# An RWKV-7 and sparse-attention trunk on one core: k first, and v worked between the steps of the triangular inverses

## The chip, the core and the metric

The kernel runs on one core of a Trainium2 chip. The metric is the device time of one launch in microseconds (us). PE is TensorE, DVE is VectorE, ACT is ScalarE, POOL is GpSimd, and SP is the queue from which the DMAs are issued.

## The reference

Two residual layers on 256 tokens of 1024 features in float32, each followed by a squared-ReLU MLP: first RWKV-7 time mixing, then sparse attention. The change touches the time mixing alone:

```python
xr, xw, xk, xv, xa, xg = (x + dx * mu[i] for i in range(6))
r, k, v = xr @ W_r, xk @ W_k, xv @ W_v
w_log = -softplus(-(w0 + tanh(xw @ w1) @ w2)) - 0.5
decay = exp(-exp(w_log))
a = sigmoid(a0 + (xa @ a1) @ a2)
g = sigmoid(xg @ g1) @ g2
kk = heads(k * k_k);  kk = kk / max(norm(kk), 1e-12)
k = k * (1 + (a - 1) * k_a)
y = wkv7_scan(r, decay, k, v, -kk, kk * a)      # S = S diag(w) + (S a) b^T + v k^T ; y = S r
y = group_norm(y) * ln_w + ln_b
y = (y + sum(r * k * r_k) * v) * g
return y @ w_out
```

## The kernel before

Features lie on the 128 partitions (8 tiles), tokens on the free axis. A weight matrix comes in units of 4 feature tiles x 256 columns (512 KB); a ring of four slots holds them. Each unit is split for precision: ACT copies `raw` to `whi` (L1124), DVE writes `wlo` = `raw` - `whi` (L1530, `rest`, called by `ahead`), and PE takes three products (L454, `unit_mm`), 24 matmuls of 128x256. PE starts a unit only when its `wlo` is written (`lo_ready`), and SP loads into a slot only when `wlo` of the unit that lay there is written. The activations are split alike: `mix_pair` (L1553) writes two tiles of x + dx * mu, ACT writes their upper part `xh` (`upper`), DVE the lower part `xl` (`lower`, L1562).

The order on every engine is written out by hand. On PE: the transposes and shift (L485 to L487), `linear8` of r, then of k with the down and up projections of w and a between its units (`wa_down` L541, `wa_up` L552), `g_down` (L569), the head sums of k (`quarter_sums`, L516), and v, with `g_up` (L583, L584), `quarter_spread` (L525), the r k sums (L606) and the transposes of BK (L612) between its units. Then the transposes of v (L628), and the triangular inverses.

The inverses: 32 pairs of heads and chunks, in two rounds (`pair`) of two streams (`s`) of eight. A stream in a round goes through 11 PE steps, each of 32 matmuls of 64x64 (`lower_products` L661, `times` L670), and between them a copy by ACT (L1288), a masked product, transposes and sums by DVE (L1741, L1744, L1746, L1736, L1733) and two masked copies by POOL (L2136). `idle_products` (L678) are matmuls whose result nobody reads. All eight PSUM banks serve the inverses, four for each stream. Behind them come `g_products` (L647), which DVE masks (L1715), and the four chunks of the scan.

On DVE the mixes of all six inputs, the decays' running sums (L1654), and all products that make AR and BK (L1679 to L1697) are written between the `ahead` calls. POOL does nothing between its first memsets and v's last eviction; then the product of the r k sums and V (L2126), the two masked copies of each stream, a memset, and three products for the gate (L2148 to L2152).

## Time and profile before

| | us |
|---|---|
| median of 3 runs | 770.68 (769.3 to 771.34) |
| the profiled execution | 770.58 |
| its span, first to last instruction | 768.5 |

| engine | busy us | share of the span |
|---|---|---|
| PE | 740.7 | 96% |
| DVE | 520.1 | 68% |
| ACT | 379.2 | 49% |
| POOL | 70.5 | 9% |

Times in rows are counted from the span's start. The mean granted clock of TensorE was 0.993 of full speed. A busy share is a mean over stages: what matters for the change is the stretch from 17.7 us, where the first linear layer starts, to 178.8 us, where `g_products` starts.

### The profile page before, as it was taken

Reading aid. Unit: us, or ns where it says so; the run is one execution under the profiler, and the core shown is the slowest. Engines: PE = TensorE matmul, PEld = TensorE weight load, DVE = VectorE, ACT = ScalarE, POOL = GpSimd, SP = SyncE. Lnnn points to the kernel's source line nnn. Section 1 sums busy time; section 2 is a strip of 40 time slices with the busy share of each in tenths; the row PEclk is TensorE's granted clock in tenths of the full one; section 3 lists DMA queues with packets and bytes.
Section 4 is the critical chain, followed back from the end, with each engine's and each line's share of the span. In section 5 each row is a group of like instructions: output and inputs, shape, how many; then the busy total and the mean of one; then the engine's idle time right before and its main releaser. Section 6 shows DMA issues by size and latency. Waiting matters only on the chain.

```text
span 768.5 us, 18778 instructions
## 1 busy us (share of the span) xinstructions
PE 740.7 (96%) x7940; PEld 695.2 (90%) x7940; DVE 520.1 (68%) x742; ACT 379.2 (49%) x584; POOL 70.5 (9%) x50
## 2 busy tenths in 40 slices
PE   7999999998999999999999999988899999999997
PEld 6988888997879999999999989866589999999997
DVE  4896985677453788785555678687858887864441
ACT  6656453211443545544444435668866544543341
POOL 0000005190130000000000010024420000000000
PEclk9999999999999999999999999999999999999999
DMA  9854330000111589967666553500045666676551
GB/s 294 272 174 137 96 101 26 5 3 2 58 57 55 165 233 237 241 191 225 193 197 193 169 165 112 164 1 2 1 147 166 203 196 191 191 218 194 191 165 55
DMA packets 110894, 109.24 MB, mean 142 GB/s; under 512 B 7120, under 2 KB 109776, under 8 KB 110704
## 3 DMA queue, kind: packets, MB, share of 16 engines
q1 hardware_dynamic: 110832, 108.34, 46.9%
q8 instruction: 48, 0.79, 0.4%
q14 instruction: 14, 0.11, 0.0%
HBM read 107.28 MB, written 1.05 MB: 141 GB/s over the span
## 4 chain that ended last, share of the span: by engine, by line
PE 84%; DVE 8%; SPq 2%; ACT 2%; DMA 1%; issue 1%; POOL 1%; ACTq 0%; DVEq 0%; POOLq 0%
PE ps L454 64%; PE ps L670 4%; DMA raw<-in_rwkv_w_in 1%; DVE Gs L1715 1%; DVE SB L2057 1%; PE ps L767 1%; PE ps L982 1%; PE ps L569 1%; PE ps L971 1%; PE ps L1001 1%; PE ps L756 1%; DVE nmx L2063 1%; DVE LT L1741 1%; PE ps L552 1%; POOL t L2126 1%
## 5 line engine op out<-in xcount | busy, mean ns | idle before, releaser
L1530 DVE TENSOR_TENSOR wlo<-raw,whi 128x1024 fp32r<-128x1024 f32 x188 | 226.1, 1225 | 88.8 <-ACT whi L1124 86.5
L1124 ACT ACTIVATE whi<-raw 128x1024 fp32r<-128x1024 f32 x124 | 130.3, 1058 | 128.1 <-PE ps L454 122.4
L454 PE MATMUL ps<-xh,whi 128*128 128x256 f32 x896 | 178.1, 280 | 2.7 <-DVE wlo L1530 1.1
L454 PE MATMUL ps<-xl,whi 128*128 128x256 f32 x896 | 175.4, 277 | 0.0
L454 PE MATMUL ps<-xh,wlo 128*128 128x256 f32 x896 | 175.2, 277 | 0.0
L454 PEld LDWEIGHTS ps<-xh,whi 128*128 128x128 f32 x896 | 135.4, 188 | 6.8 <-issue 4.3
L454 PEld LDWEIGHTS ps<-xl,whi 128*128 128x128 f32 x896 | 135.5, 188 | 0.0
L454 PEld LDWEIGHTS ps<-xh,wlo 128*128 128x128 f32 x896 | 135.4, 188 | 0.0
L1359 ACT ACTIVATE whi<-raw 128x1024 fp32r<-128x1024 f32 x64 | 68.0, 1063 | 78.0 <-PE ps L454 59.2
L454 PE MATMUL ps<-hl,whi 128*128 128x256 f32 x512 | 99.8, 276 | 0.0
L454 PE MATMUL ps<-hh,whi 128*128 128x256 f32 x512 | 99.6, 276 | 0.0
L454 PE MATMUL ps<-hh,wlo 128*128 128x256 f32 x512 | 99.6, 276 | 0.0
L454 PEld LDWEIGHTS ps<-hl,whi 128*128 128x128 f32 x512 | 77.2, 188 | 0.0
L454 PEld LDWEIGHTS ps<-hh,whi 128*128 128x128 f32 x512 | 77.0, 188 | 0.0
L454 PEld LDWEIGHTS ps<-hh,wlo 128*128 128x128 f32 x512 | 77.0, 188 | 0.0
L1867 DVE SCALAR_TENSOR_TENSOR rl<-ps,ri 128x512 f32<-128x512 f32 x32 | 22.1, 691 | 30.3 <-PE ps L454 29.9
L670 PEld LDWEIGHTS ps<-DP,LT 64*64 64x64 f32 x1024 | 30.7, 135 | 3.8 <-DVE DP L1746 2.6
L670 PE MATMUL ps<-DP,LT 64*64 64x64 f32 x1024 | 31.8, 219 | 1.9 <-DVE DP L1733 0.9
L2176 POOL TENSOR_TENSOR SB<-SB,cof 128x512 f32<-128x512 f32 (+1 forms) x16 | 24.4, 1524 | 78.3 <-DVE cof L2079 78.1
L1566 DVE TENSOR_TENSOR h<-h,ps 128x512 f32<-128x512 f32 x16 | 11.0, 688 | 29.6 <-PE ps L454 27.1
L1288 ACT ACTIVATE DP<-ps 128x512 f32<-128x512 f32 x16 | 9.6, 597 | 35.8 <-PE ps L670 35.8
L1870 DVE TENSOR_TENSOR s<-rl 128x512 f32<-128x512 f32 x32 | 22.2, 692 | 1.1
(308 smaller groups left out, 974.6 us busy)
## 6 DMA issues: line engine op xcount, KB each, us to landing
raw<-in_mlp_w SPq DMA_DIRECT2D x128, 512.0 KB, 4.5
raw<-in_rwkv_w_in SPq DMA_DIRECT2D x24, 512.0 KB, 5.1
raw<-in_nsa_w_in SPq DMA_DIRECT2D x20, 512.0 KB, 4.7
raw<-in_rwkv_w_out SPq DMA_DIRECT2D x8, 512.0 KB, 3.4
raw<-in_nsa_w_out SPq DMA_DIRECT2D x8, 512.0 KB, 3.5
cw<-in_nsa_cmp_w SPq DMA_DIRECT2D x4, 512.0 KB, 9.1
cst<-in_consts SPq DMA_DIRECT2D x1, 1047.0 KB, 11.3
xtok<-in_x SPq DMA_DIRECT2D x2, 512.0 KB, 4.2
```

What stands on the lines that cost most here:

```text
L454: last = mm(ps[:, bank0 + m, 0:T], w[:, slot, c0:c0 + P], x_[:, kk, :], start=(kk == 0 and n == 0), stop=(kk == ktiles - 1 and n == 2))
L552: last = mm(ps[:, 4 + 2 * (k % 2) + i, 0:T], lup[half, k * P:(k + 1) * P], hwa[half, :], start=True, stop=True)
L569: last = mm(ps[0:width, bank, 0:T], ldown[:, k, c0:c0 + width], mixg[:, k, :], start=(k == 0), stop=(k == FT - 1))
L670: last = mm(ps[at(e), bank, p * C:(p + 1) * C], lhs[s][at(e), p, :], DP[s][at(e), p, which, :], start=True, stop=True)
L1124: A(whi[:, s, :], raw[:, s, :], ACT.Copy).then_inc(hi_ready, 1)
L1288: A(dst, ps[:, bank, :].rearrange("p (k n) -> p k n", n=C), ACT.Copy).then_inc(sem(f"inv_act{s}"), 1)
L1359: A(whi[:, 2 * gg + j, :], raw[:, 2 * gg + j, :], ACT.Copy).then_inc(hi_ready, 1)
L1530: v.tensor_tensor(wlo[:, slot, :], raw[:, slot, :], whi[:, slot, :].bitcast(f32), ALU.subtract)\
L1566: v.tensor_tensor(h[:, 2 * g:2 * g + 2, :], h[:, 2 * g:2 * g + 2, :], ps[:, 2 * (g % 2):2 * (g % 2) + 2, 0:T], ALU.add).then_inc(ev_dve, 1)
L1867: v.scalar_tensor_tensor(rl[:, gg, :, :], ps[:, 2 * gg:2 * gg + 2, 0:T], 0.0, normal(2), ALU.max, ALU.mult)\
L1870: v.tensor_tensor(s2[:, gg, :, :], rl[:, gg, :, :], rl[:, gg, :, :], ALU.mult).then_inc(sem("s2_ready"), 1)
L2176: g.tensor_tensor(x, x, cof[:, q, b, 4 * j:4 * j + 4].unsqueeze(2).broadcast_to([P, 4, w]), ALU.mult)\
```

## The change

- The order of the three linears is k, r, v in place of r, k, v. `kk_sum`, `wa_down` and `kk_spread` come behind the first unit of r, `wa_up` behind units 1 to 4, `g_down` behind unit 5.
- The inverses start when r is done. They use three banks for each stream (`5 * s + n % 3`); banks 3 and 4 (`FILL`) serve v in half units, the transposes of BK, `g_up`, the r k sums and the transposes of v, one piece behind each step of the inverses. The idle products inside the rounds go, the five at the end stay.
- POOL takes over from DVE the mixes of a (`mixa`), g (`mixg`) and v (`mixd[0]`), as a product and a sum of 128x512 each, the products k * k_k (`kk_raw`), and three products of 128x2048 (BK's k half, AR's r half, r * r_k * k in two).
- DVE's running sums, K, Ai and Sg go in four pieces (`decay_pair`); the exponentials and the a and b halves of AR and BK in two. The copies of v's second half of rows (`v_rows_out`) stand behind the last inverse on DVE.
- SP loads the gate's projections behind r's fourth unit, `lup_g1` in four DMAs, and h behind the inverses. `g_up`'s short product runs on 32 rows in place of 128.

```diff
             for n in range(4):
                 dve.wait_ge(sem("xd_out"), 2 * n + 2)
-                mix_pair(0, mixd[0], n)
+                mix_pair(2, mixd[0], n)
...
-            lower("r", 0, 3)
+            lower("k", 0, 3)
             rest(2, 3)
             rest(3, 4)
...
+            for n in range(4):
+                mix_pair(0, mixd[1], n)
+            ahead2("k", 0)
+            lower("r", 1, 0)
+            lower("r", 1, 1)
             mix_pair(1, mixw, 0)
             mix_pair(1, mixw, 1)
+            ahead2("k", 2)
...
-            for n in range(4):
-                mix_pair(4, mixa, n)
...
@@ pool
+            def mix_pair(mu, dst, n, done):
+                two = slice(2 * n, 2 * n + 2)
...
+                settle(g.tensor_tensor(view, xd[:, two, :, 1, :], gain, ALU.mult))
+                g.tensor_tensor(view, view, xd[:, two, :, 0, :], ALU.add).then_inc(sem(done), 1)
...
+            pool.wait_ge(sem("xd_out"), FT)
+            for n in range(4):
+                mix_pair(4, mixa, n, "mix_a")
+            for n in range(3):
+                kk_raw(n)
+                mix_pair(5, mixg, n, "mix_g")
+            kk_raw(3)
+            pool.wait_ge(unit_used, U0["k"] + 8)
+            for n in range(4):
+                mix_pair(3, mixd[0], n, "mix_v")
+            mix_pair(5, mixg, 3, "mix_g")
...
+            masks(0)
+            pool.wait_ge(sem("cs_pair"), 4)
+            pool.wait_ge(sem("bk0"), 2)
+            g.tensor_tensor(arv(BK, 1), ch(K), ch(E2), ALU.mult).then_inc(sem("bk1"), 1)
...
+            g.tensor_tensor(arv(AR, 1), ch(R), ch(E1), ALU.mult).then_inc(sem("ar1"), 1)
...
+            settle(g.tensor_tensor(R[:, :, :], R[:, :, :], wide("r_k"), ALU.mult))
+            g.tensor_tensor(t11[:, :, :], R[:, :, :], K[:, :, :], ALU.mult).then_inc(sem("rk"), 1)
+            masks(1)
@@ scalar
             for g in range(4):
+                evac_of("k", K, g)
+                ahead(U0["k"] + 2 * g)
+                ahead(U0["k"] + 2 * g + 1)
                 if g == 0:
                     for n in range(4):
+                        upper("r", 1, n)
+                else:
+                    kk_square(g - 1)
@@ tensor
+            def after_r(u):
+                if u == 0:
+                    kk_sum()
+                    wa_down()
+                    kk_spread()
...
+                for k in {1: [0, 1], 2: [2, 3], 3: [4, 5], 4: [6, 7]}.get(u, []):
                     wa_up(k)
+                if u == 5:
+                    g_down()
...
+            def v_rows(q):
+
+                if q == 0:
+                    pe.wait_ge(sem("rk_copied"), 4)
+                else:
+                    pe.wait_ge(sem("v_copied"), 2)
...
+            BETWEEN = [{(0, 1): (v_half, 2), (1, 0): (v_half, 3), (2, 0): (v_half, 4), (2, 1): (v_half, 5), (3, 0): (v_half, 6),
+                        (3, 1): (v_half, 7), (4, 1): (v_half, 8), (5, 0): (v_half, 9), (5, 1): (v_half, 10), (6, 0): (v_half, 11),
+                        (7, 0): (v_half, 12), (7, 1): (v_half, 13), (8, 0): (v_half, 14), (8, 1): (v_half, 15)},
+                       {(0, 1): (b_k, 0), (1, 0): (b_k, 1), (2, 0): (b_k, 2), (2, 1): (g_up, 0), (3, 0): (g_up, 1),
+                        (4, 0): (g_up, 2), (4, 1): (g_up, 3), (5, 0): (rk_sum, 0), (5, 1): (rk_sum, 1), (6, 0): (rk_sum, 2),
+                        (6, 1): (rk_sum, 3), (7, 0): (v_rows, 0), (8, 0): (v_rows, 1)}]
...
                 for s in both:
-                    idle_products(inv_bank(s, pair, "sq1"), 4)
                     dve_did(s, 3)
                     times(s, pair, "sq1", LT, 0)
+                    between(pair, 1, s)
...
+            pe.wait_ge(sem("bkt_dve"), 3)
+            pe.wait_ge(sem("ar1"), 1)
             g_products(0)
@@ scalar, behind the last power copies
+            v_rows_out()
@@ vector
+            def decay_pair(m):
...
+            dve.wait_ge(sem("cst_rest"), 16)
+            decay_pair(0)
+            ahead(U0["r"] + 1)
+            for n in range(4):
+                lower("v", 0, n)
+            ahead(U0["r"] + 2)
+            decay_pair(1)
+            decay_pair(2)
+            ahead(U0["r"] + 3)
+            decay_pair(3)
+            ahead(U0["r"] + 4)
...
+            v_rows_out()
             mask_g(0)
```

## Rows read from the trace of the kernel before

**Rows 1.** Busy time by stage: stretch, length, busy us (instructions) of each engine, clock, DMA.
```profile
17.70:35.00 17.30, 17.20 (x147) 17.00 (x145) 14.45 (x25) 11.15 (x17) 0.00 (x0) 1.00 1.02 311
...
42.00:82.06 40.06, 40.06 (x353) 33.25 (x353) 31.14 (x47) 26.72 (x43) 0.00 (x0) 1.00 0.43 132
...
130.72:178.83 48.11, 46.25 (x1340) 43.82 (x1340) 31.97 (x46) 10.15 (x17) 23.11 (x9) 1.00 0.01 4
```
**Rows 2.** Timeline of PE, 119 to 187 us: start, us, instructions, [idle before, releaser].
```profile
119.59 1.97 PE L628 MATMUL ps<-cst,V 128*128 128x128 f32 x16 [0.69 <-ACT V L1197]
...
125.30 1.99 PE L678 MATMUL ps<-cst 128*128 128x256 f32 x8
...
130.72 9.55 PE L670 MATMUL ps<-DP,LT 64*64 64x64 f32 x320 [0.29 <-DVE DP L1746]
...
149.70 2.03 PE L661 MATMUL ps<-BK,AR 64*64 64x64 f32 x64
...
176.41 2.43 PE L678 MATMUL ps<-cst 128*128 128x256 f32 x10
178.76 7.42 PE L647 MATMUL ps<-AR,BK 64*128 64x128 f32 x128
```
**Rows 3.** The chain that ended last, 36 to 112 us: start, us, what.
```profile
36.03 5.69 PE ps L454 x48
...
50.99 0.21 PE ps L541
...
58.02 1.06 PE ps L552 x8
...
73.94 6.88 PE ps L569 x31
...
87.91 0.43 PE ps L583 x2
...
100.47 1.94 PE ps L525 x64
...
108.07 3.43 PE ps L606 x8
```
**Rows 4.** Timeline of DVE, 23 to 29 us.
```profile
23.52 3.96 DVE L1553 SCALAR_TENSOR_TENSOR mixd<-xd,par 128x256 f32<-128x256 f32 x8
27.62 1.23 DVE L1530 TENSOR_TENSOR wlo<-raw,whi 128x1024 fp32r<-128x1024 f32 x1
```
**Rows 5.** Timelines of DVE and POOL, two places where both read SBUF.
```profile
124.91 0.69 DVE L1741 TENSOR_TENSOR LT<-Lr,cst 128x512 f32<-128x512 f32 x1 [0.84 <-ACT Lr L1288]
...
126.39 0.92 DVE L1746 TENSOR_TENSOR DP<-DP,cst 128x512 f32<-128x512 f32 x1
127.23 1.75 DVE L1741 TENSOR_TENSOR LT<-Lr,cst 128x512 f32<-128x512 f32 x1
...
125.05 6.75 POOL L2136 TENSOR_TENSOR E<-Lr,cst 128x512 f32<-128x512 f32 x4 [0.80 <-ACT Lr L1288]
...
516.04 1.89 POOL L2176 TENSOR_TENSOR SB<-SB,cof 128x1024 f32<-128x1024 f32 x1 [6.13 <-DVE cof L2079]
516.56 1.41 DVE L2033 TENSOR_SCALAR csm<-csm 128x32 f32<-128x32 f32 x1
```
**Rows 6.** Timelines of POOL and DVE: operations that nothing held up.
```profile
165.70 4.54 POOL L2150 TENSOR_TENSOR t<-t,Gt 128x2048 f32<-128x2048 f32 x1
207.37 1.26 POOL L2158 TENSOR_TENSOR YF<-YF,Gt 128x512 f32<-128x512 f32 x1 [33.45 <-DVE YF L1783]
...
166.63 1.25 DVE L1733 TENSOR_TENSOR DP<-DP,ps 128x512 f32<-128x512 f32 x2
```
**Rows 7.** Timelines of DVE and ACT: the copies of v's rows.
```profile
121.59 2.48 DVE L1705 COPY UV<-ps 64x1024 f32<-64x1024 f32 x2 [4.25 <-PE ps L628]
...
120.78 2.06 ACT L1281 ACTIVATE UV<-ps 64x1024 f32<-64x1024 f32 x2 [1.24 <-PE ps L628]
```
**Rows 8.** Busy time by stage, 226 to 230 us; columns as in rows 1.
```profile
226.00:230.00 4.00, 4.00 (x22) 2.36 (x21) 2.20 (x4) 1.84 (x4) 0.00 (x0) 0.60 0.29 100
```

More of the change, by code:

```diff
@@ L553, in wa_up, with g_down @@
                 last.then_inc(sem("up_pe"), 1)
-            def after_k(u):
+            def g_down():
+                pe.wait_ge(*mixed("g", 4))
+                pe.wait_ge(sem("lora_g_in"), 16 * 6)
+                pe.wait_ge(sem("g_copies"), 1)
+                pe.wait_ge(sem("up_out"), 14)
+                for c0, bank in ((0, 4), (P, 5)):
+                    for k in range(FT):
+                        last = mm(ps[:, bank, 0:T], ldown_g[:, k, c0:c0 + P], mixg[:, k, :], start=(k == 0), stop=(k == FT - 1))
+                last.then_inc(sem("lora_h"), 1)
@@ L636, in at, with between @@
+            def between(pair, step, s):
+                if (step, s) in BETWEEN[pair]:
+                    work, n = BETWEEN[pair][step, s]
+                    work(n)
+            v_half(0)
+            v_half(1)
             def at(e):
@@ L709, in _ @@
                     times(s, pair, "add2", LT, 1)
+                    between(pair, 2, s)
                 for s in both:
@@ L715, in _ @@
                     times(s, pair, "add3", LT, 1)
+                    between(pair, 3, s)
                 for s in both:
@@ L718, in _ @@
                     times(s, pair, "add4", LT, 1)
+                    between(pair, 4, s)
                 for s in both:
@@ L722, in _ @@
                     times(s, pair, "m32a", E32, 1)
+                    between(pair, 5, s)
                 for s in both:
@@ L726, in _ @@
                     times(s, pair, "m32b", LT, 0)
+                    between(pair, 6, s)
                 for s in both:
@@ L730, in _ @@
                     times(s, pair, "m64a", E64, 1)
+                    between(pair, 7, s)
                 for s in both:
@@ L734, in _ @@
                     times(s, pair, "m64b", LT, 0)
+                    between(pair, 8, s)
             idle_products(inv_bank(0, NPAIR - 1, "m64a"), 5)
@@ new lines, in _ @@
+            lower_copy(0, 0)
+            lower_copy(1, 0)
+            ahead(U0["v"])
+            power_copy(0, 0, "sq1")
+            v_out(0)
+            power_copy(1, 0, "sq1")
+            ahead(U0["v"] + 1)
+            power_copy(0, 0, "sq2")
+            power_copy(1, 0, "sq2")
+            ahead(U0["v"] + 2)
+            v_out(1)
+            ahead(U0["v"] + 3)
+            power_copy(0, 0, "m32a")
+            power_copy(1, 0, "m32a")
+            v_out(2)
+            power_copy(0, 0, "m64a")
@@ new lines, in _ @@
+            power_copy(1, 0, "m64a")
+            v_out(3)
+            lower_copy(0, 1)
+            lower_copy(1, 1)
+            bkt_copy(0)
+            power_copy(0, 1, "sq1")
+            power_copy(1, 1, "sq1")
+            power_copy(0, 1, "sq2")
+            bkt_copy(2)
+            power_copy(1, 1, "sq2")
+            for g in range(4):
+                gate_out(g)
+            power_copy(0, 1, "m32a")
+            rk_copy(0)
+            power_copy(1, 1, "m32a")
+            for j in range(1, 4):
+                rk_copy(j)
@@ L1746, in _ @@
                     v.tensor_tensor(prod, power, cc("eye64").unsqueeze(1).broadcast_to([P, NP_, C]), ALU.add).then_inc(done, 1)
+                if pair == 0:
+                    ahead(U0["v"])
                 for s in range(2):
@@ L1749, in _ @@
                     turn_over(s, DP[s][:, :, 0, :])
+                if pair == 0:
+                    ahead(U0["v"] + 1)
+                else:
+                    bkt_copy(1)
                 for s in range(2):
@@ L1754, in _ @@
                     add_to_product(s, DP[s][:, :, 1, :], "add2")
+                if pair == 0:
+                    ahead(U0["v"] + 2)
                 for s in range(2):
@@ L1758, in _ @@
                     add_to_product(s, DP[s][:, :, 1, :], "add3")
+                if pair == 0:
+                    ahead(U0["v"] + 3)
                 for s in range(2):
```

522 lines of the change are left out of this document (259 added, 263 removed).

## The prediction

> **What bounds the kernel now.** I read the busy time by stage first. PE is the engine with the least room in every stage of the stretch that the change touches: busy all of 42 to 82 us, 46.25 of 48.11 us in the inverses, while DVE has 31.14 of 40.06 and 31.97 of 48.11 [rows 1]. From 17.7 to 35 us the second engine is close behind: DVE 14.45 of 17.30 us. POOL does nothing until 119 us.
>
> The timeline of PE says what its busy time in the inverses is made of. Ten `times` take 9.55 us, 0.955 each; two `lower_products` 2.03; but eight matmuls of L678, whose result nobody reads, stand twice in each round at 1.99 us and ten at the end at 2.43 [rows 2]. So the work of the inverses is 2 x (2 x 1.0 + 20 x 0.955) = 42.2 us of the 55.8 between their first matmul (122.99) and `g_products` (178.76). The rest is PE waiting in a chain PE, ACT, DVE, PE, half of it dressed as work. That is what the change wants.
>
> **What the change can give at best.** From 17.7 to 178.76 us PE has waits and idle products of: 1.3 and 0.2 us ahead of the seventh and the ninth unit (the chain shows the seventh at 36.03 [rows 3], where 17.7 + 6 x 2.83 = 34.7 was possible), 0.9 and 0.5 around v's transposes, 4.8 at each round's start, 0.6 inside each. Sum 13.8. `g_up` has 16 pairs of instructions at 0.43 = 6.9 us [rows 3]; its short product now runs on 32 rows, two column groups in different row groups, where two such products can share the time of one as L541 and L542 do now at 0.21 us a pair [rows 3]: 5.2 us, 1.7 less. If nothing new waited, `g_products` would start at 178.76 - 13.8 - 1.7 = 163.3. I now go through what waits instead.
>
> **POOL's new work and DVE.** This decides the case. At 124.9 us DVE (mask, transpose, sum) and POOL (four masked copies of 128x512) run side by side, both reading SBUF. POOL's four take 6.75 us, 1.70 each. DVE's L1741 takes 0.69 us when it is first and 1.75 the second time; L1746 takes 0.92 [rows 5]. The times fit strict turns: POOL's first waits 0.55 for L1741 and works 1.15 (to 126.75); L1746 has waited for that and ends at 127.31; POOL's second, waiting since 126.75, then works to 128.43; L1741, issued at 127.23, ends at 128.98, 0.55 behind it. So each waits for the other's whole instruction, and POOL gets its turn though DVE's next is queued. At 516 us a DVE operation on 32 elements takes 1.41 us, ending as POOL's ends [rows 5]. What reads PSUM and one tile of SBUF does not wait: L1733 keeps 0.65 us beside POOL's 4.54 [rows 6]. By the Trainium skill ("SBUF — State Buffer", Who interferes with whom) this is a lock held for a whole instruction, between a DVE instruction with two SBUF inputs and a GpSimd one that reads SBUF; this trace agrees, and the rule speaks against moving the mixes to POOL.
>
> Nearly all of DVE's work in the k phase has two SBUF inputs: the mixes, `lower`, `wlo`. A POOL product with a broadcast gain costs 1.89 / 2 = 0.95 us per 512 elements [rows 5], a sum 1.14 to 1.26 [rows 6]: 1.07 on average, two to a mix pair. POOL starts when the last `xd` is out, at 18.6 us, and issues the next operation 0.1 us behind the last. DVE's queue is never empty there, so each POOL operation pushes DVE's queue back by 1.07 us, and each DVE instruction (0.44 to 1.15 us) pushes POOL's.
>
> Taking turns, DVE's queue runs so. Before, its eight mixes for the second linear run 23.52 to 27.5 and `wlo` of the fifth unit ends at 28.85 [rows 4]; PE wants that unit at 29.0. Ahead of it now lie 8 POOL operations of `mixa`, one `kk_raw` and two of `mixg`: 28.85 + 11 x 1.07 = 40.6 us. (The second `kk_raw` waits for K's second eviction, which stands on ACT behind four `upper` that wait for those eight mixes.) Then two `wlo`, two `lower`, four mixes, and `wlo` of the seventh unit: 5.6 us of work and 6 more POOL operations: 40.6 + 5.6 + 6.4 = 52.6; I take 52.2, since one falls into a wait. PE starts the seventh unit at 52.2 where 34.7 was possible, and k ends at 52.2 + 5.7 = 57.9 (5.69 for two units [rows 3]), against 41.7 for the first linear before. The cover that this work lacks is DVE's slack, 2.85 us of 17.3. The load order helps by 1.3 us (k's fifth unit no longer queues behind the gate's weights) and is in these numbers.
>
> **From k to the inverses.** Eleven more POOL operations follow until about 76 us, beside `wlo` of r; PE works on what it has. PE's sum: eight units 22.7; `kk_sum` 1.0; `wa_down` 16 steps of 0.21 and the first, 3.7; `kk_spread` 1.94; `wa_up` 4 x 1.06 = 4.2; `g_down` 6.88 + 0.28 = 7.2 [rows 3]: 40.7. I add 0.9 for `kk_sum` waiting for the last square and 1.3 for `wa_up` waiting for the sigmoids behind a table load: r ends at 100.8. Two halves of v, 2.8: the inverses start at 103.6. DVE from 75.7: four `decay_pair` of 3.9, five `wlo`, four `lower`, four halves of AR and BK of 1.19: 27.1, at 102.8. PE is last by a hair; without POOL's operations DVE would have had many us to spare.
>
> **The inverses with fillers.** First round: 21.1 us, 14 halves of v at 1.42 = 19.9. A stream's first DVE chain (copy 0.6, mask, transpose, sum 2.3 to 3.4 with POOL beside) outlasts its filler: waits of 1.0 and 0.9; the first `wlo` of DVE between the steps, one POOL turn late, 2.1. Later `wlo` can wait for POOL's 4.54 [rows 6] each, and I find PE still filled by 1.4 us pieces. 21.1 + 19.9 + 4.2 = 45.2. Second round until the last `m64a`: 2.0 + 18 x 0.955 = 19.2 (the two `m64b` left out), three `b_k` 2.9, `g_up` 5.2, r k sums 3.43 [rows 3], first rows of v 0.98 [rows 2]; 31.7, waits 3.2: 34.9.
>
> **The tail is new.** Before, `g_products` start 4.3 us behind the last `m64a`, with the idle products (2.43) covering DVE's last sum. Now ACT copies v's first rows behind its last power copy, 0.75 + 2.06 [rows 7]; only then PE has the banks for the second transposes, 0.98; `m64b` of the second stream 0.96; DVE's sum 0.7, and behind it two copies, 2.48 [rows 7], which `g_products` wait for, since they write these banks. With the semaphores 8.2 us: 3.9 more than before.
>
> **Sum.** 103.6 + 45.2 + 34.9 + 8.2 = 191.9 against 178.76: 13.1 us later. What follows (masks, scan, layers) is untouched: POOL's gate products end near 198, before the scan wants them, h is loaded 40 us before its use. I add 0.8 for the clock: PE stands still for 7 and 6 us in the k phase; in the scan of now, where PE has gaps, the granted clock is 0.60 from 226 to 230 us [rows 8], that is, mostly the 1.2 GHz level. The first such spell falls into PE's waiting anyway. Against the profiled execution, 770.58, which lies 0.1 under the median: 784.5; I say 784.
>
> **Rivals.**
> - DVE and POOL do not hold each other up, or only where a lone wide operation meets one (gain). Then the seventh unit starts at 34.8, DVE is done with AR and BK at 85, PE starts the inverses at 86.2, and 4 us of their waits go: 86.2 + 84.3 = 170.5, 8.3 us earlier: 762. For it: every case in rows 5 has few instructions, and none is a `SCALAR_TENSOR_TENSOR`, as the mixes are. Against it: three operations of rows 5 agree to 0.05 us with turns, at both streams. It decides from the point where the DVE queue loses less than about 4 us before the fifth unit.
> - Half of it: DVE gets two instructions in for one of POOL's, while POOL waits for its own semaphore. Of 17 operations 9 fall ahead of the seventh unit, 8 us less: 776.
> - The inverses are worse than found: `wlo` on DVE waits for whole POOL operations of 4.54 us three times in round one, and the sums and transposes queued behind it hold PE. Three full waits less what fillers cover (1.4 each): 9 more, 793.
> - The change does not overlap at all, because a chain of copies through ACT sets each step: then the idle products' place is taken by waits and little is gained from fillers; this gives the previous case or more.
>
> **How the numbers follow.** Turns as computed: 0.62, 777 to 791. Two for one: 0.12, 770 to 777. No holding up: 0.20, 757 to 768. Worse inverses: 0.06, above 791. The unknown prices: the mixes on POOL at 0.95 to 1.26 each change 17 operations by 3 us down or up; the waits in the inverses 4 us either way. Range 766 to 791: below it lies 0.14, most of the third case, and above it 0.06. A measurement here tells apart about 0.3%, 768.4 to 773.0. Faster 0.21, same 0.05, slower 0.74.
>
> **What would show it.** PE's idle time ahead of the fifth and seventh unit of k, put down to DVE `wlo`, some 7 and 6 us; DVE's mixes beside POOL at 1.2 to 1.6 us in place of 0.48, and POOL's at 1.5 to 2.3; k ending near 58, `lower_products` near 104, no idle products inside the rounds, `g_products` near 192 with 3 to 4 us of waits for UV copies ahead of it. If the mixes stay at 0.48 beside POOL, the first rival is right and k ends at 40.5. If k ends near 58 and `g_products` start before 185, I mis-sized the rounds.

## The result and the profile after

| | before | after |
|---|---|---|
| median, us | 771.01 (769.3 to 771.38) | 800.34 (799.22 to 801.44) |
| span of the profiled execution | 768.5 | 799.6 |
| first matmul of k (r before) | 17.70 | 18.14 |
| `lower_products`, first round | 122.99 | 110.03 |
| `lower_products`, second round | 149.70 | 160.49 |
| `g_products` | 178.76 | 207.99 |
| first matmul of o0, behind the scan | 235.65 | 266.03 |

The changed kernel is slower: ratio 1.0386 [1.0364, 1.0408], +29.3 us where I forecast +13, and 9 us above the range that I gave (766 to 791). Of the 31.1 us between the spans 29.2 have arisen by `g_products`; the scan takes 1.15 us more, the layers behind it 0.7. (The scan's length scatters by as much: it is 56.9 us in the kernel before, 58.0 here, 57.7 in b1, whose scan is that of the kernel before, and 55.6 to 58.7 in the others.) From here on I compare stages of the profiled executions: between the first matmul of the first linear and the first round; the rounds; the rest. In some executions (those shown of e3, e6 and c1 are such) the layers behind the scan take 540 us where all others take 533, and no run here shows why; so the medians scatter by some us, and the stages are the better measure.

The busy time by stage of the changed kernel; its columns are those of rows 1: stretch, length, busy us of PE, PEld, DVE, ACT and POOL, granted clock, DMA.
```profile
18.00:35.00 17.00, 12.00 (x99) 11.43 (x97) 16.40 (x14) 7.81 (x11) 15.45 (x11) 0.97 0.54 158
35.00:53.00 18.00, 14.20 (x96) 14.03 (x96) 17.26 (x19) 7.48 (x11) 10.08 (x7) 0.74 0.48 144
53.00:110.00 57.00, 49.14 (x440) 43.68 (x440) 42.39 (x52) 33.55 (x51) 17.74 (x12) 0.88 0.39 121
110.00:160.00 50.00, 44.59 (x870) 41.65 (x870) 30.77 (x30) 11.67 (x17) 27.11 (x9) 1.00 0.17 52
160.00:208.00 48.00, 41.85 (x800) 33.21 (x800) 22.40 (x29) 15.42 (x23) 21.03 (x8) 1.00 0.05 13
```
Read against [rows 1]: PE was busy 17.20 of 17.30 us in the first stretch and has now 12.00 of 17.00, while DVE's 16.40 busy us hold 14 instructions where 14.45 held 25. DVE is not doing more, it is taking longer for each. The clock of 0.74 and 0.88 in the next two rows is new as well. In the rounds PE is 5 and 6 us short of full; the only idle products left in them are those at the end (2.43 us).

The timelines of DVE and POOL, 25 to 48 us (start, us, instructions, idle before and releaser):
```profile
28.02 8.91 DVE L1661 SCALAR_TENSOR_TENSOR mixd<-xd,par 128x256 f32<-128x256 f32 x8
37.08 2.36 DVE L1638 TENSOR_TENSOR wlo<-raw,whi 128x1024 fp32r<-128x1024 f32 x2
...
27.09 2.15 POOL L2231 TENSOR_TENSOR mixa<-mixa,xd 128x512 f32<-128x512 f32 x1
...
38.21 2.12 POOL L2238 TENSOR_TENSOR KK<-K,par 128x512 f32<-128x512 f32 x1 [2.59 <-ACT K L1264]
...
47.70 1.48 POOL L2238 TENSOR_TENSOR KK<-K,par 128x512 f32<-128x512 f32 x1 [4.24 <-ACT K L1264]
```
The eight mixes for the second linear took 3.96 us before [rows 4] and take 8.91, beside POOL operations of 1.2 to 2.2 us. Where POOL waits for K's evictions (2.59 and 4.24 us), `wlo` is back at 1.14 us each.

PE's timeline, 38 to 110 us. The unit that starts at 38.45 is k's fifth, the one at 55.58 r's first.
```profile
38.45 0.76 PE L465 MATMUL ps<-xh,whi 128*128 128x256 f32 x2 [6.56 <-DVE wlo L1638]
39.01 0.63 PE L465 MATMUL ps<-xl,whi 128*128 128x256 f32 x2
...
55.58 0.77 PE L465 MATMUL ps<-xh,whi 128*128 128x256 f32 x2 [2.93 <-issue]
...
105.23 0.80 PE L623 MATMUL ps<-xh,whi 128*128 128x256 f32 x2 [5.12 <-ACT R L1264]
```
The granted clock after the three waits, by stretch:
```profile
40.00:42.00 2.00, 2.00 (x12) 2.00 (x11) 2.00 (x2) 0.54 (x2) 1.92 (x3) 0.50 0.95 285
...
56.00:58.00 2.00, 2.00 (x11) 2.00 (x11) 2.00 (x2) 0.20 (x1) 1.92 (x2) 0.50 0.67 202
...
105.00:107.00 2.00, 1.77 (x8) 1.77 (x9) 1.78 (x2) 1.13 (x2) 0.00 (x0) 0.50 0.68 234
```
After each of the three waits PE works for 4 to 6 us at 0.50, the 1.2 GHz level: pairs of matmuls start 0.43 us apart instead of 0.23. That costs 2.9, 2.6 and 2.0 us. Ahead of k's seventh unit, where I had forecast a second wait of some 6 us, there is none.

ACT's timeline ahead of the wait of 5.12:
```profile
96.55 1.06 ACT L1318 ACTIVATE E<-CSm 128x1024 f32<-128x1024 f32 x1 [5.49 <-DVEq L1758]
...
98.94 1.90 ACT L1322 ACTIVATE CSm<-CSm 128x2048 f32<-128x2048 f32 x1
...
101.80 1.28 ACT L1325 ACT_TABLE_LOAD   x1
...
104.58 0.60 ACT L1264 ACTIVATE R<-ps 128x512 f32<-128x512 f32 x1
```
PE had finished r at 100.1. The last eviction of r, which the first half of v waits for, stands on ACT behind the exponentials, and these waited 5.49 us for DVE's last decay pair.

PE in the rounds: first the start of the first one, then the end of the second.
```profile
114.32 1.15 PE L729 MATMUL ps<-DP,LT 64*64 64x64 f32 x32 [0.62 <-DVE DP L1833]
115.39 0.51 PE L623 MATMUL ps<-xh,whi 128*128 128x256 f32 x2
...
117.70 1.15 PE L729 MATMUL ps<-DP,LT 64*64 64x64 f32 x32 [0.65 <-DVE DP L1833]
120.62 2.08 PE L729 MATMUL ps<-DP,LT 64*64 64x64 f32 x64 [1.77 <-DVE LT L1823]
122.63 0.51 PE L623 MATMUL ps<-xh,whi 128*128 128x256 f32 x2
...
124.21 2.08 PE L729 MATMUL ps<-DP,LT 64*64 64x64 f32 x64
...
184.99 1.15 PE L729 MATMUL ps<-DP,LT 64*64 64x64 f32 x32
186.07 1.13 PE L652 MATMUL ps<-hg,lup_g 128*128 128x256 f32 x4
187.13 0.70 PE L656 MATMUL ps<-hg,lup_g 32*128 32x256 f32 x4
187.76 1.15 PE L729 MATMUL ps<-DP,E 64*64 64x64 f32 x32
...
202.32 1.09 PE L675 MATMUL ps<-cst,V 128*128 128x128 f32 x8 [1.85 <-ACT UV L1366]
203.34 1.15 PE L729 MATMUL ps<-DP,LT 64*64 64x64 f32 x32
204.42 2.43 PE L737 MATMUL ps<-cst 128*128 128x256 f32 x10
207.99 4.25 PE L706 MATMUL ps<-AR,BK 64*128 64x128 f32 x71 [1.14 <-DVE UV L1792]
```
A `times` alone between two pieces takes 1.08 us from its start to the next (184.99 to 186.07), where ten in a row take 9.55 [rows 2]; half a unit of v takes 1.58 (122.63 to 124.21), where one of eight units in a row takes 1.42. Each change between the two kinds of product costs some 0.13 us, and the changed kernel changes over twice for each piece. Where a product of another line but of the same 128*128 kind follows, as `g_up` behind a unit in the kernel before (87.51 to 87.75), the distance is the usual 0.24, so it is the kind that costs and not the new product. `g_up` takes 1.69.

### The profile page after: what moved, and what is told of

Same layout as the page of the kernel before. It is cut to its first block, busy times and chain, and to the rows that moved or that the text cites. A ratio compares the mean times of both kernels' runs of the same rounds, so it can differ in the third digit from the quotient of the medians.

```text
span 799.6 us, 18736 instructions
## 1 busy us (share of the span) xinstructions
PE 747.7 (94%) x7908; PEld 699.1 (87%) x7908; DVE 526.6 (66%) x717; ACT 379.7 (47%) x592; POOL 132.8 (17%) x82
## 3 DMA queue, kind: packets, MB, share of 16 engines
HBM read 107.28 MB, written 1.05 MB: 135 GB/s over the span
## 4 chain that ended last, share of the span: by engine, by line
PE 79%; DVE 14%; ACT 4%; issue 2%; DMA 1%; ACTq 0%; SPq 0%; DVEq 0%
PE ps L465 58%; PE ps L729 4%; PE ps L623 3%; DVE wlo L1638 2%; DVE mixd L1661 1%; DVE SB L2155 1%; DVE Gs L1802 1%; PE ps L834 1%; DVE xl L1670 1%; ACT SB L1570 1%; DVE nmx L2161 1%; PE ps L1049 1%; PE ps L1038 1%; PE ps L823 1%; DMA xtok<-in_x 1%
## 5 line engine op out<-in xcount | busy, mean ns | idle before, releaser
L1638 DVE TENSOR_TENSOR wlo<-raw,whi 128x1024 fp32r<-128x1024 f32 x188 | 239.5, 1293 | 94.8 <-ACT whi L1191 84.5
L465 PE MATMUL ps<-xh,whi 128*128 128x256 f32 x832 | 167.4, 283 | 13.0 <-DVE wlo L1638 7.1
L465 PE MATMUL ps<-xl,whi 128*128 128x256 f32 x832 | 165.0, 280 | 0.0
L465 PE MATMUL ps<-xh,wlo 128*128 128x256 f32 x832 | 164.6, 280 | 0.0
L465 PEld LDWEIGHTS ps<-xh,whi 128*128 128x128 f32 x832 | 127.8, 191 | 16.2 <-issue 7.7
L465 PEld LDWEIGHTS ps<-xl,whi 128*128 128x128 f32 x832 | 128.1, 191 | 0.0
L465 PEld LDWEIGHTS ps<-xh,wlo 128*128 128x128 f32 x832 | 127.6, 191 | 0.0
L729 PE MATMUL ps<-DP,LT 64*64 64x64 f32 x1024 | 34.3, 220 | 5.4 <-DVE DP L1833 3.7
L2262 POOL TENSOR_TENSOR E<-Lr,cst 128x512 f32<-128x512 f32 x8 | 13.7, 1738 | 63.6 <-ACT Lr L1334 63.6
```

The costliest lines, as they stand in the source:

```text
L465: last = mm(ps[:, bank0 + m, 0:T], w[:, slot, c0:c0 + P], x_[:, kk, :], start=(kk == 0 and n == 0), stop=(kk == ktiles - 1 and n == 2))
L729: last = mm(ps[at(e), bank, p * C:(p + 1) * C], lhs[s][at(e), p, :], DP[s][at(e), p, which, :], start=True, stop=True)
L1638: v.tensor_tensor(wlo[:, slot, :], raw[:, slot, :], whi[:, slot, :].bitcast(f32), ALU.subtract)\
L2262: g.tensor_tensor(dst[:, :, :], Lr[s][:, :, :], cc(name).unsqueeze(1).broadcast_to([P, NP_, C]), ALU.mult)\
```

## The experiments

Stage times, all from the timelines of PE; "stage 1" runs from the first matmul of the first linear to the first `lower_products`, the second round to `g_products`.

| kernel | stage 1 | round 1 | round 2 | first matmul to `g_products` | span | ratio to before |
|---|---|---|---|---|---|---|
| before | 105.3 | 26.7 | 29.1 | 161.1 | 768.5 | 1 |
| after | 91.9 | 50.5 | 47.5 | 189.9 | 799.6 | 1.0386 [1.0364, 1.0408] |
| e1 | 75.4 | 50.5 | 47.5 | 173.3 | 782.6 | 1.0227 [1.0162, 1.0292] |
| e2 | 80.5 | 50.7 | 47.5 | 178.8 | 787.5 | 1.0225 [1.0201, 1.025] |
| e3 | 84.5 | 52.3 | 47.5 | 184.3 | 799.8 | 1.0289 [1.0242, 1.0336] |
| e4 | 87.3 | 52.2 | 47.5 | 187.0 | 795.9 | 1.0396 [1.0333, 1.0458] |
| e5 | 91.4 | 50.6 | 48.4 | 190.4 | 800.3 | 1.0377 [1.0311, 1.0443] |
| e6 | 91.2 | 48.7 | 47.5 | 187.3 | 803.0 | 1.0343 [1.0285, 1.04] |
| e8 | 104.2 | 28.3 | 47.5 | 180.0 | 790.6 | 1.0243 [1.0182, 1.0303] |
| e9 | 94.3 | 28.4 | 47.5 | 170.2 | 779.6 | 1.0191 [1.0107, 1.0274] |
| c1 | 105.9 | 28.9 | 35.4 | 170.1 | 784.9 | 1.0156 [1.0079, 1.0233] |
| c2 | 97.5 | 28.9 | 35.4 | 161.8 | 773.1 | 0.9955 [0.992, 0.999] |
| c3 | 93.2 | 28.9 | 35.4 | 157.5 | 766.2 | 0.9987 [0.9954, 1.0019] |
| b1 | 104.4 | 26.2 | 28.5 | 159.1 | 767.2 | 0.999 [0.9961, 1.0018] |

**e1: POOL's mixes and K k_k read nothing** (memsets of the same tiles).
```diff
-settle(g.tensor_tensor(view, xd[:, two, :, 1, :], gain, ALU.mult))
-g.tensor_tensor(view, view, xd[:, two, :, 0, :], ALU.add).then_inc(sem(done), 1)
+settle(g.memset(view, 0.0))
+g.memset(view, 0.5).then_inc(sem(done), 1)
...
-g.tensor_tensor(KK[:, two, :], K[:, two, :], gain, ALU.mult).then_inc(sem("kk_raw"), 1)
+g.memset(KK[:, two, :], 0.5).then_inc(sem("kk_raw"), 1)
```


> The changed kernel with POOL's 16 mix instructions for a, g and v and the 4 products k * k_k replaced by memsets of the same tiles: same queues, same waits, but POOL reads no SBUF there (part of the computation is left out). Theory (DVE and POOL take turns over whole instructions when both read SBUF): DVE's mixes go back to 0.48 us each and wlo to 1.15 to 1.23, PE's waits of 1.4, 0.5, 6.6 and 2.9 us in the k phase and the two spells of half clock behind them go, k ends near 41 instead of 52.7 us, and the kernel takes about 784 us (780 to 788). Rival (the order k first, the order of the queues or the loads cost the time, not POOL): DVE's times stay, k ends past 50, 797 to 803 us.


The timeline of DVE in e1:
```profile
23.79 3.57 DVE L1661 SCALAR_TENSOR_TENSOR mixd<-xd,par 128x256 f32<-128x256 f32 x7
27.50 2.36 DVE L1638 TENSOR_TENSOR wlo<-raw,whi 128x1024 fp32r<-128x1024 f32 x2
```
Seven mixes at 0.51 and the `wlo` of the fifth unit 9.6 us earlier, with as many POOL instructions in the same order. The memsets are also shorter (0.53 us for 1.2 to 2.2), but it isn't their length: DVE's instructions right beside them show no delay at all (the two `xl` at 19.55 take 1.31 us, in the changed kernel at 20.91 they take 2.99). Stage 1 is 16.5 us shorter, the rounds are as they were, and the median of 787.7 us lies in the forecast. The turns of DVE and POOL cost 16.5 us of the changed kernel, and with them their consequences, such as the half clock. The other result weighs as much: without them the kernel is still 12.2 us behind the kernel before at `g_products`. PE's wait for r's last eviction is in e1 as long as ever (5.13 us), so that one has nothing to do with the turns.

**e2: the mixes back on DVE** (POOL keeps K k_k; shown are the mixes of a, those of v and g go behind `kkr`'s reciprocal and ahead of the decay pairs).
```diff
             pool.wait_ge(sem("xd_out"), FT)
-            for n in range(4):
-                mix_pair(4, mixa, n, "mix_a")
...
             ahead2("k", 4)
+            for n in range(4):
+                mix_pair(4, mixa, n, "mix_a")
             ahead2("k", 6)
```


> The changed kernel with the mixes of a, g and v back on DVE, a behind r's first two wlo, v and g where DVE waits for the head sums and the sigmoids; POOL keeps only the four products k * k_k. Theory of turns: DVE gets 10.6 us more of its own work but loses no turns; k ends near 41, the inverses start at 90 to 95 instead of 110 us, 780 to 785 us in all. Rival (DVE's load, not the turns, starved PE): the inverses start no earlier than 110 and the kernel takes 800 or more.


Stage 1 is 11.4 us shorter, 5 less than in e1: DVE now carries 24 mixes more. Doing POOL's work itself is cheaper for DVE than sharing the memory with it. The size was missed, though: the inverses start at 98.5 us (forecast 90 to 95) and the median is 788.6 (780 to 785), with new waits of PE (2.52 us for the mixes, 2.2 in all for K's evictions and a `wlo`) and the old one of 5.09 for r's eviction.

**e3: ACT's queue in r.** The third eviction and a split go ahead of the second pair of exponentials, the gate's sigmoids and the fourth eviction ahead of the wide one.
```diff
-            for half in range(2):
-                part = slice(4 * half, 4 * half + 4)
+            def exps(half):
+                part = slice(4 * half, 4 * half + 4)
...
+            exps(0)
             evac_of("r", R, 2)
-            act.wait_ge(sem("e2_ready"), 2)
-            A(E1[:, :, :], CSm[:, :, :], ACT.Exp, scale=-DECAY).then_inc(sem("e1_ready"), 1)
             ahead(U0["r"] + 5)
...
+            exps(1)
             ahead(U0["r"] + 6)
             evac_of("r", R, 3)
+            act.wait_ge(sem("e2_ready"), 2)
+            A(E1[:, :, :], CSm[:, :, :], ACT.Exp, scale=-DECAY).then_inc(sem("e1_ready"), 1)
```


> The changed kernel with ACT's queue reordered alone: r's third eviction behind the first half of the exponentials, the two sigmoids of the gate ahead of the second half, r's fourth eviction ahead of the long exponential E1. Theory (PE's wait of 5.1 us at 100 us and the half clock behind it come from r's last eviction queueing on ACT behind exponentials that wait for DVE's last running sums): PE waits under 1.5 us there, the inverses start 5 to 7 us earlier, 793 to 796 us. Rival (DVE's AR and BK halves are what the inverses wait for there): the wait moves from v's first half to the first lower products, 798 to 801 us.


PE's timeline in e3, the first half of v:
```profile
99.32 0.51 PE L623 MATMUL ps<-xh,whi 128*128 128x256 f32 x2 [0.69 <-ACT R L1264]
```
0.69 us of waiting where there were 5.12, and no half clock behind it (a pair of 0.51, not 0.80). Stage 1 is 7.4 us shorter: 4.4 are this wait, 1.9 the half clock behind it, and 1.0 stems from r, where the half clock behind the wait of 2.93 us happened to be shorter. 1.8 go back in the first round, where the granted clock is 0.57 from 134 to 138 us and was 1.00 in the changed kernel: 5.6 kept.

**e4: the clock kept up.** 14, 6 and 11 idle products in PE's waits ahead of k's fifth unit, of r and of v.
```diff
+                if u == 3:
+                    keep_warm(14)
+                if u == 7:
+                    keep_warm(6)
...
+            keep_warm(11)
             v_half(0)
```


> The changed kernel with matmuls whose result nobody reads put where PE waits: 14 behind k's fourth unit, 6 behind its eighth, 11 ahead of v's first half, about as long as the waits (6.0, 2.6 and 4.7 us); nothing else is changed. Theory (the waits cost twice, since the granted clock is 0.50 to 0.58 for 5 to 6 us behind each of them): the clock stays at 1.0, the unit behind each takes 2.85 us instead of 5.6, 5.5 and 4.9, and 6 to 8 us come back: 792 to 795 us. Rival (the slow units have another cause, or the time is taken back by the next wait for wlo): 798 us or more.


PE's timeline in e4:
```profile
48.92 0.47 PE L465 MATMUL ps<-xh,whi 128*128 128x256 f32 x2 [3.16 <-DVE wlo L1652]
```
Stage 1 is 4.6 us shorter, 2.8 at `g_products`; the median, 799.0, shows nothing of it where I had forecast 792 to 795, so the rival was right. PE was faster by more than that, but then stood waiting again: ahead of the seventh unit of k a wait of 3.16 us for `wlo` appeared that the slow clock had covered. Half clock behind a wait is worth less than it looks where the engine that caused the wait is still behind.

**b1: in the kernel before, POOL's masked copies start behind DVE's first chain.**
```diff
             for pair in range(NPAIR):
+                pool.wait_ge(sem("inv_dve1"), NDVE * pair + 3)
                 for s in range(2):
```


> The kernel before, with one wait more on POOL: its four masked copies of a round start when DVE has made the third product of the second stream. Theory of turns: at each round's start DVE's L1741 of the second stream falls from 1.75 to 0.69 us and L1746 from 0.92 to 0.69, the second stream's first product comes 1.1 us or more earlier, and two rounds give 2.2 to 3 us: 768.0 to 768.8 in all, with POOL's copies at 1.15 us each instead of 1.70. Rival (these times have another cause): DVE's times stay and so does the kernel's.


The timeline of POOL in b1:
```profile
128.46 4.97 POOL L2137 TENSOR_TENSOR E<-Lr,cst 128x512 f32<-128x512 f32 x4 [5.13 <-DVE DP L1746]
```
The four copies take 4.97 us alone, 1.24 each, against 6.75 beside DVE [rows 5], and DVE's mask 0.69 both times. That is the reading of rows 5 confirmed in the other direction. Both rounds together are 1.05 us shorter; I had expected twice that and more, and the kernel's time is the same. PE's timeline shows why: at these places it had waited only 0.29, 0.31 and 0.29 us in the kernel before, and these waits are gone; the rest of DVE's delay lay under the idle products, which are still there.

**e8: v ahead of the inverses, a bare first round.**
```diff
-            BETWEEN = [{(0, 1): (v_half, 2), (1, 0): (v_half, 3), (2, 0): (v_half, 4), (2, 1): (v_half, 5), (3, 0): (v_half, 6),
...
+            BETWEEN = [{},
...
-            v_half(0)
-            v_half(1)
+            linear8("v", xh[0], xl[0], "v")
```


> The changed kernel with all of v ahead of the inverses, as whole units in four banks, and nothing between the steps of the first round (the second round as in the changed kernel). Theory (each piece put between the steps costs PE about 0.27 us of starts and ends, 1.58 for 1.42 and 1.08 for 0.955, and does not remove the chain's waits at the round's start): the first round takes 26 to 28 us instead of 50.5, v 23 instead of 27, and the kernel is 2 to 6 us faster than the changed one, 794 to 798 us. Rival (the pieces cover 5 us or more of waiting): slower than the changed kernel by 2 us or more.


PE's timeline in e8:
```profile
126.84 1.73 PE L728 MATMUL ps<-DP,LT 64*64 64x64 f32 x32 [2.17 <-DVE DP L1830]
...
130.19 11.26 PE L728 MATMUL ps<-DP,LT 64*64 64x64 f32 x320 [1.62 <-DVE DP L1830]
```
`g_products` come 9.9 us sooner, more than the 2 to 6 us of the forecast. Two things are in that. Stage 1 grew by 12.3 us for 14 halves that take 19.9 in a row, so 7.6 us of the wait and half clock of e3 went: v as a linear starts in other banks and does not wait for r's last eviction. And the round fell by 22.2 us, the whole time of its 14 halves at 1.58. Bare, the round takes 28.3 for 21.1 of products: 4.4 of waits (2.17, 1.62, 0.46, 0.17) and 2.3 of half clock behind the first of them (1.73 us for a `times` of 1.15, 11.26 for ten of 9.55). So v between the steps gains nothing from those 7 us. It keeps the clock up, but the waits of the filled round (0.62, 0.65, 1.77, 2.36) and the changes of kind take as much.

**e6: v in whole units, seven pieces instead of fourteen.**
```diff
+            def v_unit(u):
+                v_half(2 * u)
+                v_half(2 * u + 1)
...
+            BETWEEN = [{(0, 1): (v_unit, 1), (2, 0): (v_unit, 2), (3, 0): (v_unit, 3), (4, 1): (v_unit, 4), (5, 1): (v_unit, 5),
+                        (7, 0): (v_unit, 6), (8, 0): (v_unit, 7)},
```


> The changed kernel with v between the steps of the first round in seven whole units instead of fourteen halves; nothing else. Theory (switching between the wide and the narrow matmuls costs): seven switches less at 0.27 us, the first round 1 to 2.5 us shorter than 50.5 us, 798 to 799.5 us. Rival (small pieces cover waits that large ones do not): the first round longer than 50.5.


The round is 1.8 us shorter, as forecast, but not for the one reason. PE's waits are 1.8 us less (1.56, 1.77 and 0.22, where there were 5.40 in all), and the seven pieces less, 1.8 at 2 x 0.13, are about offset by a half clock at the start that the changed kernel doesn't have:
```profile
119.46 3.51 PE L732 MATMUL ps<-DP,LT 64*64 64x64 f32 x64 [1.77 <-DVE LT L1826]
```
So e6 fits the price of a change and doesn't prove it; the distances in the timeline do (a whole unit between steps takes 3.03 us, two halves 3.16).

**e5: v's rows early, the r k sums last**, so that the tail behind the last `m64a` is gone; v's rows go to (2, 1) and (3, 1).
```diff
-                        (4, 0): (g_up, 2), (4, 1): (g_up, 3), (5, 0): (rk_sum, 0), (5, 1): (rk_sum, 1), (6, 0): (rk_sum, 2),
-                        (6, 1): (rk_sum, 3), (7, 0): (v_rows, 0), (8, 0): (v_rows, 1)}]
+                        (5, 0): (g_up, 0), (5, 1): (g_up, 1), (6, 0): (g_up, 2), (6, 1): (g_up, 3), (7, 0): (rk_sum, 0),
+                        (7, 1): (rk_sum, 1), (8, 0): (rk_sum, 2), (8, 1): (rk_sum, 3)}]
```


> The changed kernel with the order of the second round's pieces changed: v's transposes and their copies behind the transposes of BK, then the gate's products, the r k sums last. Theory (behind the last m64a PE waits 1.9 us for ACT's copies of v's rows and 1.1 for DVE's, with idle products between, since v's rows come last): from the last m64a to g_products 6 us instead of 8.6, and from the second round's start to g_products 44 to 45 instead of 47.5: 796 to 798 us. Rival (that time is the chain's of the inverses): 47 or more.


My theory missed: the second round takes 48.4 us, not 44 to 45. The tail went (2.32 us of idle products stand between the last sum and `g_products`), but the same copies held PE in the middle, and the clock fell behind that wait (0.55 and 0.60 from 188 to 192 us). PE in e5:
```profile
186.21 1.10 PE L652 MATMUL ps<-hg,lup_g 128*128 128x256 f32 x4 [2.27 <-DVE UV L1795]
...
187.88 1.75 PE L729 MATMUL ps<-DP,E 64*64 64x64 f32 x32
189.55 2.07 PE L652 MATMUL ps<-hg,lup_g 128*128 128x256 f32 x4
```
All pieces share two banks. Wherever v's rows stand, the next piece waits for 2.48 us of copies on DVE, which is also in the chain.

**e9: e2, e3 and e8 together.** 

> The whole computation, with the changed kernel's order k, r, v, its banks and its second round, but the three causes found so far undone together: the mixes are on DVE (e2: lower_products 11.4 us earlier), ACT's queue of r takes the third eviction ahead of the second exponentials (e3: 7.4 us, of which some 2 go back in the first round), and v is done as one linear ahead of a bare first round (e8: first round and v together 9.7 us shorter). My theory is that these are separate costs of the change and nothing else is slower than before: g_products start at 18 + (104.2 - 11.4 - 7.4) + 28.3 + 47.5 = 179.2 us, within 2 us of the kernel before (178.8), and the median is 771 to 775. Rival (the parts cover the same time twice, since DVE with the mixes back becomes the last engine ahead of the inverses): lower_products stay more than 92 us behind the first matmul of k, g_products start after 185, and the time is 778 or more.


A miss: `g_products` stand 170.2 us behind the first matmul, 19.7 less than in the changed kernel but still 9.1 more than before, and the median is 785.8 where I had 771 to 775. I had added 7.4 us for e3 and the 7.6 that are in e8, and these are the same wait: e8's 104.2 us of stage 1 less e2's 11.4 are 92.8, and 94.3 was found, so e3 added nothing. PE's remaining waits in stage 1 sum to 7.9 us (0.67, 0.68, 0.87 for K's evictions, 2.36 for the mixes of a, 1.95 for KK, 0.66, 0.69): DVE is busy 58.4 of the 63 us from 17 to 80. All three marks of the rival came true (stage 1 over 92 us, `g_products` behind 185, 778 us or more).

**c1: pieces only where the rounds wait.** On e9; POOL multiplies beside v, b_k and v's rows stand in the first round, ACT makes all UV copies. POOL's first masks go behind its products.
```diff
+            BETWEEN = [{(0, 1): [(b_k, 0)], (1, 0): [(b_k, 1)], (2, 1): [(b_k, 2)], (3, 1): [(v_rows, 0)], (6, 1): [(v_rows, 1)]},
+                       {(0, 1): [(g_up, 0)], (1, 0): [(g_up, 1)], (2, 1): [(g_up, 2)], (3, 1): [(g_up, 3)],
+                        (5, 0): [(rk_sum, 0), (rk_sum, 1)], (7, 1): [(rk_sum, 2), (rk_sum, 3)]}]
...
-            masks(0)
             pool.wait_ge(sem("cs_pair"), 4)
```


> A candidate, the whole computation: e9_causes, and POOL multiplies BK, AR and the r k terms while PE does v (it stood idle there), so the transposes of BK and V, the gate's path and the r k sums can be spread over both rounds, one each behind the first steps, where a bare round waits 2.2 and 1.6 us for DVE's first chain; ACT makes all UV copies in the middle of the rounds, so the tail after the last m64b goes, and the masked copies of POOL start behind DVE's first chain. If pieces fill the waits of both rounds and the tail is gone, the two rounds take 28.3 + 26.7 + 16.3 of pieces - 6.5 of waits filled = 65 us instead of 75.8, g_products start at 168 to 170 us and the median is 760 to 763, below both kernels. The rival, from the changed kernel's rounds, is that pieces cost their own time and more wherever they stand (98 us of rounds there for 91 at the old prices): then only the tail goes, 4 us, and the time is 767 to 771.


The two rounds take 64.2 us, as forecast (65), against 75.9 in e9. The first round takes 28.9 with five pieces in it, 5.2 us of work; bare it took 28.3. Its waits are down to 1.9 us (0.94, 0.17, 0.76) and the clock does not fall. Not all of that is the pieces: moving POOL's masks shortened the first round by 0.5 us in b1, and the bare round had 2.3 us of half clock that this one has not. PE in the first round of c1:
```profile
123.82 2.08 PE L717 MATMUL ps<-BK,AR 64*64 64x64 f32 x64
125.83 1.09 PE L639 MATMUL ps<-cst,BK 128*128 128x128 f32 x8
127.86 1.15 PE L726 MATMUL ps<-DP,LT 64*64 64x64 f32 x32 [0.94 <-DVE DP L1846]
128.94 1.09 PE L639 MATMUL ps<-cst,BK 128*128 128x128 f32 x8
129.96 4.88 PE L726 MATMUL ps<-DP,LT 64*64 64x64 f32 x160
```
But stage 1 grew by 11.6 us, and the median is 784.9 where I had forecast 760 to 763. DVE and POOL beside v:
```profile
91.46 24.57 DVE L1642 TENSOR_TENSOR wlo<-raw,whi 128x1024 fp32r<-128x1024 f32 x7
...
90.55 5.36 POOL L2269 TENSOR_TENSOR BK<-K,E 128x2048 f32<-128x2048 f32 x1 [41.80 <-DVE BK L1788]
...
107.24 5.44 POOL L2277 TENSOR_TENSOR t<-R,K 128x2048 f32<-128x2048 f32 x1
```
Seven `wlo` take 24.57 us, 8.0 of their own and 16.6 behind POOL's four products, of which three take 5.4 us instead of 4.54 [rows 6]: the same turns, in a place where I had looked only at idle engines.

**c2: c1 with these products on DVE**, in its gaps beside v.
```diff
             ahead(U0["r"] + 7)
+            v.tensor_tensor(arv(BK, 1), ch(K), ch(E2), ALU.mult).then_inc(sem("bk1"), 1)
+            ahead(U0["v"])
+            ahead(U0["v"] + 1)
+            v.tensor_tensor(arv(AR, 1), ch(R), ch(E1), ALU.mult).then_inc(sem("ar1"), 1)
```


> A second candidate, the whole computation. The rounds of c1_spread took 64.2 us, but POOL's four multiplications beside v held up seven wlo of DVE (24.6 us for 7 of 1.14) and gave 11.6 us back ahead of the inverses. Here DVE, which stands idle 2.4, 3.1 and 9.4 us beside v in e9_causes, makes BK, AR and the r k terms itself (2.3 + 2.3 + 3.5 us) and POOL nothing; the product that PE's gate path waits for (1.95 us) is ahead of the mixes of v. If turns were the whole cause of c1's loss, lower_products start at 111.9 - 0.7 - 1.7 = 109.5 us, g_products at 173.7, 5 us ahead of the kernel before (178.8), and the median is 764 to 767, below both kernels. The rival: DVE has no room for 8.1 us more beside v's wlo, PE waits for them there, lower_products start after 114 and the time is 770 or more.


Stage 1 is 8.4 us shorter than in c1; it missed the forecast by 5.7, of which 3.6 are waits of PE at the start of v (0.96, without a releaser in the profile, and 2.65 for `wlo`), behind the decay pair and the halves of AR and BK. The median is 771.5, not 764 to 767. The ratio is under 1 by 0.45%, but `g_products` stand 161.8 us behind the first matmul against 161.1 in the kernel before, so I take it for the layers' scatter and not for a gain.

**c3: c2 with these `wlo` ahead of them, and K k_k on ACT.**
```diff
             ahead(U0["r"] + 3)
+            ahead(U0["r"] + 4)
             decay_pair(3)
+            ahead(U0["r"] + 5)
...
-                act.wait_ge(sem("kk_raw"), g + 1)
+                for k in (2 * g, 2 * g + 1):
+                    A(KK[:, k, :], K[:, k, :], ACT.Copy, scale=pv("k_k", k)).then_inc(sem("kk_raw"), 1)
```


> A third candidate, the whole computation, on c2_dve_products. What c2 still loses against its own PE work: PE waits 0.96 and 2.65 us for the wlo of v's first two units, which DVE makes behind its last decay pair and behind all four halves of AR and BK; and 2.2 us at the end of k, where DVE's mixes for the a path take 5.3 us beside POOL's K*k_k instead of 3.9. Here these two wlo go ahead of the decay pair and of the halves, and ACT, which is two thirds busy there, makes K*k_k (8 of 0.38 us), so POOL has nothing left in this stage. If those three waits go, the stage from the first matmul of k to the inverses takes 97.5 - 3.6 - 1.4 = 92.5 us, the rounds stay at 64.2, g_products start 156.8 us behind the first matmul of k (161.1 in the kernel before), and the median is 766 to 768. The rival: the next thing in each queue is late by as much (ACT's evictions of K, 0.7 to 0.9 us each, behind the added copies), the stage stays above 95.5 us and the median above 769.5.


Stage 1 falls by 4.3 of the 5 us; two waits have moved, one to `kk_sum` (2.54, for ACT's squares behind the added copies), one (2.17, `wlo`) has stayed. `g_products` are 3.6 us nearer to the first matmul than in the kernel before. In the time of the whole kernel that can't be told from nothing: 768.86 us median (forecast 766 to 768) beside 772.54, 0.9987 [0.9954, 1.0019]. So the order k, r, v can be made as good as the old one. That it beats it is not shown.

## Why the prediction was wrong in size and right in sign

The forecast was 784 us in a range of 766 to 791; 800 was measured. By my own terms 16.1 us net are missing at `g_products`, and the largest share, 11.7, arose in one step, the stage from the end of k to the inverses.

- **Turns of DVE and POOL: right, over-counted.** The fifth unit's `wlo` ended at 38.3 (forecast 40.6), k at 52.6 (57.9). I let POOL work without a pause; it waited 2.6 and 4.2 us for K's evictions, and DVE then ran at full speed. So k ended 5.3 us sooner than forecast. Of the two waits of PE that I named as signs, 7 and 6 us, only the first came (6.56); two small ones ahead of it (1.38 and 0.51) I had not seen. The trace agrees with the page of the Trainium skill named in the prediction ("SBUF — State Buffer", Who interferes with whom). e1, b1 and c1 show it in three places: 3.57 us for seven mixes against 8.91 for eight, 1.24 against 1.70 a masked copy, 3.5 against 1.14 a `wlo`.
- **"From k to the inverses": the step that failed most.** I wrote that "PE is last by a hair" and that r needs 40.7 + 0.9 + 1.3 us. PE was at the end of r at 100.1, near my 100.8, but only because k ended early. DVE had AR and BK's halves done at 102.4, as I had it (102.8). From the end of k to the inverses it took 57.4 us for my 45.7: a wait of 2.93 for r's first `wlo` (the profile names no releaser, but DVE makes four `wlo` in 7.71 us there, beside POOL's mixes of v); 5.12 for ACT's eviction; 2.6 and 2.0 at half clock. I had sized DVE's queue and PE's queue in that stage and not ACT's, in which an eviction that PE needs stood behind exponentials that wait for DVE. e3 shows that term: 6.3 us, 4.4 of waiting and 1.9 of half clock. The same wait stands in e1, where POOL holds nothing up, so it belongs to the order of ACT's queue.
- **The clock: 0.8 us forecast, 7.5 found** ahead of the rounds (2.9, 2.6 and 2.0; the last two are in the 57.4 us above). The scan's 1.15 us are within its scatter. I wrote that the first spell "falls into PE's waiting anyway". It fell on the unit behind the wait. e4 shows that 4.6 us of stage 1 hang on it.
- **The first round: 45.2 forecast, 50.5 found.** The mis-sized terms are the halves of v, 14 x 1.58 where I took 1.42 (+2.2), `times` between pieces at 1.08 where I took 0.955 (+1.7), and the waits, 5.4 for 4.2. My sum had priced the pieces in full, so this is a matter of size. What fell is the idea of the change, that pieces fill the steps' waits: without v's 14 pieces the round is 22.2 us shorter (e8), all that they take.
- **The second round to the last `m64a`: 34.9 forecast, 38.9 found.** `g_up` takes 1.69 a piece, 6.8 us and not 5.2. Of the 1.69, 0.26 are the two changes; the 1.43 left are less than the 1.72 of before and more than my 1.30, so the short product of 32 rows (four matmuls in 0.63 us) saved two thirds of what I had put. The r k sums take 1.06 each instead of 0.86, the rest is the changes of kind.
- **The tail: right** (8.6 for 8.2, with 1.85 for ACT's and 1.14 for DVE's copies).
- Sum at `g_products`: 191.9 - 5.3 (k's end) + 11.7 + 5.3 + 4.0 + 0.4 (tail) = 208.0.

Some slips of arithmetic don't change the forecast: the gaps and idle products sum to 13.7 and not 13.8, the first round's waits to 4.0 and not 4.2, the 5.6 us of DVE ahead of the seventh unit hold one `wlo` besides the seventh's and not two, and DVE's 27.1 us are some 28 by the prices given.

The rival without any holding up fell with e1's 16.5 us. The rival of worse inverses was right that `wlo` waits for whole POOL operations (4.35 and 3.68 us at 121.0 and 136.7) and that the time goes above 791, but its mechanism is a small part: 1.2 us more of waits than forecast in that round. The nearest in effect was the one I gave no chance of its own, that the fillers don't overlap; its reason, ACT's copies setting each step, is not what the rows show, since all four waits of the filled round are for DVE. And it explains little of the miss: e8 gives back 9.9 us, most of them the same wait as e3's. What stays open: how the 7.6 us between e8 and the changed kernel divide between the bank that v starts in and the clock, and which of its three changes (pieces, masks, copies) makes how much of c1's shorter rounds.

## What to carry over

Idle time beside a busy engine is worth only what the filler really displaces: size the pieces to the waits of the bare loop, and put them in those two or three places. Five pieces of 1 us made the first round 0.6 us longer (with POOL's masks moved as well), fourteen pieces of 1.6 made it longer by all of their 22. Before work moves from VectorE to an idle GpSimd, ask what else reads the state buffer then; here it was cheaper to leave it (11 us) and even for VectorE to take more. Walk the queue of every engine through the changed stage, also the one that is two thirds idle: one eviction behind a waiting exponential cost 6 us. And when an experiment's total agrees with a price, look at the waits and the clock too: in e3 and e6 part of the total was the clock.
